# Depthwise convolution of a channel block: three parts of three lags between the projections, or all nine lags in one place

**Trace summary.** How to read it: one execution, slowest core, us unless ns; L and a number is a source line. 1 busy time by engine, 2 the same in 40 slices (tenths; PEclk the granted TensorE clock), 3 DMA queues, 4 the chain that set the end, 5 groups by cost and what they waited for, 6 DMA issues and landing times.

```text
span 1814.1 us, 45741 instructions; the slowest of 8 cores (1805.7 to 1814.1 us)
## 1 busy us (share of the span) xinstructions
PE 1772.7 (98%) x17212; PEld 897.1 (49%) x17212; DVE 1125.5 (62%) x1804; ACT 793.1 (44%) x1411; POOL 446.3 (25%) x508
## 2 busy tenths in 40 slices
PE   5899999999999999999999999999999999999997
PEld 2455545555555544444554454554444455445453
DVE  3236697434787832869642488774276964248786
ACT  5125633323665423653432466542265333236433
POOL 2134401122611032720103261102263010326000
PEclk9999999999999999999999999999999999999999
DMA  8775305386524177920426641416892051751223
GB/s 206 146 160 129 63 1 94 59 169 162 148 42 85 25 163 177 242 48 2 81 52 136 155 127 26 78 29 153 201 243 49 1 82 34 141 118 51 44 36 128
DMA packets 123094, 185.28 MB, mean 102 GB/s; under 512 B 13984, under 2 KB 73504, under 8 KB 119040
## 3 DMA queue, kind: packets, MB, share of 16 engines
q0 software_dynamic: 51888, 116.33, 33.3%
q1 hardware_dynamic: 64656, 60.77, 11.9%
q10 hardware_dynamic: 6336, 5.26, 0.9%
HBM read 208.49 MB, written 20.97 MB: 126 GB/s over the span
## 4 chain that ended last, share of the span: by engine, by line
PE 96%; DMA 2%; DVE 1%; issue 1%; SPq 0%; ACT 0%; DVEq 0%; ACTq 0%; POOLq 0%
PE ps L561 25%; PE ps L468 25%; PE ps L600 25%; PE ps L578 12%; PE ps L491 6%; PE ps L423 1%; PE ps L504 1%; PE ps L547 1%; DMA wr<-w 1%; DMA phases<-phases 1%; PE ps L443 0%; DVE x L1024 0%; PE ps L535 0%; DMA x<-x 0%; DVE slot L1024 0%
## 5 line engine op out<-in xcount | busy, mean ns | idle before, releaser
L468 PE MATMUL ps<-slot,wr 128*128 128x512 bf16 (+3 forms) x2304 | 473.9, 361 | 7.3 <-DMA wr<-w 5.6
L561 PE MATMUL ps<-slot,wr 128*128 128x512 bf16 (+4 forms) x2304 | 480.1, 357 | 0.5 <-DVE rr L1062 0.5
L468 PEld LDWEIGHTS ps<-slot,wr 128*128 128x128 bf16 x2304 | 217.8, 98 | 233.5 <-issue 30.4
L561 PEld LDWEIGHTS ps<-slot,wr 128*128 128x128 bf16 x2304 | 220.7, 98 | 219.5 <-issue 9.1
L1321 POOL DMA_DIRECT2D wr<-w x308 | 166.1, 558 | 649.6 <-PE ps L578 414.9
L1037 DVE SCALAR_TENSOR_TENSOR phases<-tmp,ps 128x512 bf16<-128x512 f32 (+2 forms) x144 | 91.5, 636 | 328.6 <-PE ps L468 248.1
L789 ACT ACTIVATE slot<-ps 128x512 bf16<-128x512 f32 (+4 forms) x288 | 158.2, 551 | 224.7 <-PE ps L561 223.1
L776 ACT ACTIVATE tmp<-ps 128x512 f32<-128x512 f32 (+2 forms) x144 | 80.0, 557 | 384.1 <-PE ps L468 366.5
L578 PE MATMUL ps<-slot,wr 128*128 128x512 bf16 (+3 forms) x1152 | 247.5, 358 | 0.0
L1332 POOL TENSOR_TENSOR cw<-band,prm_sb 128x1152 bf16<-128x1152 f32 x48 | 104.8, 2188 | 579.3 <-PE ps L491 579.1
L1218 DVE TENSOR_TENSOR x<-x,ps 128x512 f32<-128x512 f32 (+1 forms) x288 | 178.0, 624 | 106.4 <-PE ps L600 104.5
(11 more groups left out here) (82 smaller groups left out, 1327.9 us busy)
## 6 DMA issues: line engine op xcount, KB each, us to landing
wr<-w POOLq DMA_DIRECT2D x308, 256.0 KB, 7.6
wr<-wps POOLq DMA_DIRECT2D x48, 256.0 KB, 7.6
vreg<-phases SPq DMA_DIRECT2D x128, 88.0 KB, 6.6
phases<-phases SPq DMA_DIRECT2D x120, 88.0 KB, 2.3
x<-x POOLq DMA_DIRECT2D x8, 1024.0 KB, 20.9
phases<-x SPq DMA_DIRECT2D x6, 1024.0 KB, 16.2
out<-x POOLq DMA_DIRECT2D x6, 1024.0 KB, 5.9
out<-x POOLq DMA_DIRECT2D x6, 768.0 KB, 5.8
```

The lines of the kernel that those rows point to most:

```text
L468: mm = q.matmul(out=o[:, lo:N[c]], lhsT=wr[:, w, k * 128:k * 128 + 128], rhs=hn(g, c)[:, k, lo:], start=(k == 0), stop=(k == NQ - 1))
L561: mm = q.matmul(out=o[:, lo:N[c]], lhsT=wr[:, w, k * 128:k * 128 + 128], rhs=hn(g, c)[:, k, lo:], start=(k == 0), stop=(k == NQ - 1))
```

**Starting point.**

| | us |
|---|---|
| median of 2 runs (lowest to highest) | 1857.45 (1816.61 to 1898.29) |
| the profiled execution's own time | 1815.82 |
| its span on the core shown | 1814.1 |
| spans of the 8 cores | 1805.7 to 1814.1 |
| TensorE matmul busy (PE) | 1772.7, 98% |
| VectorE busy (DVE) | 1125.5, 62% |
| ScalarE busy (ACT) | 793.1, 44% |
| GpSimd busy (POOL) | 446.3, 25% |
| mean granted TensorE clock | 0.996 to 0.998 of full speed |
| chain of waits, share of PE | 96% |

**Reference program.**

```python
CONV_WIDTH = 31
def conformer_conv_branch(h, w_in, dw, dw_b, ln_g, ln_b, w_out):
    p = jnp.einsum('bsd,de->bse', h, w_in)
    a, b, z = jnp.split(p, 3, axis=-1)
    u = a * jax.nn.sigmoid(b)
    u = lax.conv_general_dilated(
        u, dw[:, None, :].astype(u.dtype), window_strides=(1,),
        padding=[(CONV_WIDTH - 1, 0)],
        dimension_numbers=('NWC', 'WIO', 'NWC'),
        feature_group_count=CONV_INNER) + dw_b
    u = layernorm(u, ln_g, ln_b)
    u = jax.nn.silu(u) * jax.nn.silu(z)
    return jnp.einsum('bse,ed->bsd', u, w_out)

# for each layer i: x <- x + Mixer_i(rmsnorm(x, norm_g[i])); one more rmsnorm at the end
```

**Patch.**

`conv` loses its parameter `part`: its waits, then all nine lags, then the signal, are issued in one go, behind the third chunk of the projections. The sums of the block before follow directly. Among the z projections, block 6 stands whole behind the second and block 7 whole behind the fifth, with the sums of block 6 directly behind block 7 instead of one projection later. The other engines' programs are the same.

```diff
--- before.py
+++ after.py
@@ -34,7 +34,6 @@
 NJ = 9
 HC = 8
 GR = 4
-PART = ((0, 1, 2), (3, 4, 5), (6, 7, 8))
 HALF = S // 2
 US = S + HC
 NLAY = 4
@@ -469,31 +468,29 @@
                                   rhs=hn(g, c)[:, k, lo:], start=(k == 0), stop=(k == NQ - 1))
                 mm.then_inc(m_p, 1)
 
-            def conv(g, e, part):
+            def conv(g, e):
                 n, w = conv_no(g), e % 2
                 t, L, _ = layer(g)
                 lo = s_lo(t, L)
-                if part == 0:
-                    q.wait_ge(d_uph[w], 16 * GR * (4 * n + e // 2 + 1))
-                    if t:
-                        q.wait_ge(a_head, 8 * (n - 2) + e + 1)
-                    q.wait_ge(g_cw, 8 * n + e + 1)
-                    if e == 0:
-                        q.wait_ge(v_u, EVICT[("a", g, 1, 2)])
-                        last = SUM_NO[(t, L, 2) if L or t == 0 else (t - 1, 4, 2)]
-                        wait_read(last)
-                        wait_read(last - 1)
-                    else:
-                        q.wait_ge(v_ph, 8 * n + e)
-                for i in PART[part]:
+                q.wait_ge(d_uph[w], 16 * GR * (4 * n + e // 2 + 1))
+                if t:
+                    q.wait_ge(a_head, 8 * (n - 2) + e + 1)
+                q.wait_ge(g_cw, 8 * n + e + 1)
+                if e == 0:
+                    q.wait_ge(v_u, EVICT[("a", g, 1, 2)])
+                    last = SUM_NO[(t, L, 2) if L or t == 0 else (t - 1, 4, 2)]
+                    wait_read(last)
+                    wait_read(last - 1)
+                else:
+                    q.wait_ge(v_ph, 8 * n + e)
+                for i in range(NJ):
                     for r in range(4):
                         for c in range(4):
                             mm = q.matmul(out=ps[3 + r][32 * c:32 * c + 32, lo:S],
                                           lhsT=cw[w][32 * r:32 * r + 32, c * NJ + i, :],
                                           rhs=uph[w][32 * r:32 * r + 32, c, HC - i + lo:HC - i + S],
                                           start=(i == 0), stop=(i == NJ - 1), skip_group_check=True)
-                if part == 2:
-                    mm.then_inc(m_conv, 1)
+                mm.then_inc(m_conv, 1)
 
             def stat(g, e):
                 n = conv_no(g)
@@ -625,32 +622,21 @@
                                 spread(*key)
                         if g in (0, 2) and (e, c) in FOLD_SLOT:
                             fold(g, FOLD_SLOT.index((e, c)))
-                        if (e, c) == (2, 1):
-                            conv(g, 0, 0)
                         if (e, c) == (2, 2):
-                            conv(g, 0, 1)
-                            conv(g, 0, 2)
-                        if e >= 3:
-                            conv(g, e - 2, c)
-                        if e >= 3 and c == 1:
+                            conv(g, 0)
+                        if e >= 3 and c == 2:
+                            conv(g, e - 2)
                             stat(g, e - 3)
                     for i in range(24):
                         c, e = i // 8, i % 8
                         proj_z(g, c, e)
                         if g in (0, 2) and i == 0:
                             fold(g, 15)
-                        if i == 0:
-                            conv(g, 6, 0)
                         if i == 1:
-                            conv(g, 6, 1)
-                            conv(g, 6, 2)
+                            conv(g, 6)
                             stat(g, 5)
-                        if i == 3:
-                            conv(g, 7, 0)
                         if i == 4:
-                            conv(g, 7, 1)
-                            conv(g, 7, 2)
-                        if i == 5:
+                            conv(g, 7)
                             stat(g, 6)
                         if i == 6:
                             stat(g, 7)
```

**After the run.** Change in run time: +3.3%.

The kernel became slower: 1.033 times the time before, 95% interval 1.0277 to 1.0383. The profiled execution took 1870.1 us, where that of before took 1815.8 us. Most of the changed kernel's other runs were longer still, up to 2161.9 us, with the granted clock low on one die or both; the ratio leaves those out.

The account below looks back on a forecast made before the run. TensorE was taken as the bound. Savings of 3.3 us (blocks 1 to 5), 1.0 us (blocks 0, 6, 7) and 0.1 us (sums) made 4.4 us a pass, 26 us for six, from 1815.8 us: 1790 us, range 1780 to 1812 us.

Parts of the forecast that it names:

- That TensorE bounds the kernel: Whole span: TensorE is busy for 98% and holds 96% of the chain of waits, so its savings shorten the span.
- The saving by fewer bursts, 26 us: Convolution and projections on TensorE: fewer short bursts and breaks save 4.4 us a pass, 26 us for six.
- Nothing else should hold it back: Evictions, reordering DMAs, inputs and projection banks keep enough slack, with ScalarE 44% and VectorE 62% busy; no added time.
- The instruction supply as a rival: Bursts of 144 matmuls: 0.89 us stall in each of 48 adds 43 us, giving 1833 us; slower by over 2%: 0.05.

**Why the prediction was wrong.**

**The main cause.** TensorE ran out of instructions. The convolution of a block of channels is 144 matmuls of 32x32, each with a weight load: 288 instructions, run in 1.75 us when gathered. TensorE's stream comes in transfers of 256 instructions, and the next came too late: the engine stood still for up to 5.7 us in the middle of bursts, or in the sums or projections behind them. Those stops sum to 54 to 63 us on every core, against 0.6 to 3.5 us before. That they are of the stream is shown: with 128 more instructions ahead of TensorE's program the stops came 128 instructions earlier in it, in other bursts, still at 187 or 188 modulo 256, and the time stayed at 1.033 of before.

**That TensorE bounds the kernel, so that what it saves or loses is the kernel's: right.** Its matmuls were 98% busy before. It is also what made each stop count.

**The saving by fewer bursts, 26 us: right.** With only four of the nine lags computed, in one burst and in three parts, no such stop appeared, and gathering saved TensorE 26.4 us of busy time, and 18 us of the kernel's time (0.9628 against 0.9729 of before). The close total is in part luck: 78 bursts fewer at 0.23 and 0.1 us each are 18 us in the convolution and 8 us in the projections, and the busy times fell by 13.5 and 12.9 us. The Trainium skill, "TensorEngine Tiling (Array Packing)", section "Key Properties", says that a change of the tiling mode drains TensorE. The times agree with such a cost, about 0.1 us for each break of the projections and 0.23 us for each burst; that it is the drain, no run here shows.

**"Nothing else should hold it back": this is the step that failed.** It put every new wait at nothing. The prediction checked banks, evictions and inputs, and those did stay harmless: on core 6 the waits for VectorE's input were 7.0 us before and 6.1 us after, and 3.3 us for ScalarE were new. What held the change back was the supply of instructions, with 54 to 63 us of stops, and the sum had nothing for it.

**The instruction supply as a rival, priced at 43 us: the right mechanism, mis-sized and given too small a chance.** It was named from one stop of 0.89 us in a burst of the kernel before, and priced as the same stop in each of 48 bursts, net 1833 us. There were 25 to 29 stops a core (of over 0.55 us) for 48 bursts, but they took 2.1 us on average, 54 to 63 us in all. The chance of slower by over 2% was put at 0.05. The rows just ahead of that stop already held a warning:

```profile
709.39 0.89 PE L491 MATMUL ps<-phases,cw 32*32 32x352 bf16 x48
710.21 1.90 PE L561 MATMUL ps<-slot,wr 128*128 128x512 bf16 x8
712.04 1.11 PE L491 MATMUL ps<-phases,cw 32*32 32x352 bf16 x78
```

Two neighbouring bursts, 48 and 96 matmuls with one group of eight z projection matmuls between them, had run short in the kernel before, behind the 78th of the second; the change puts 144 together with nothing between.

**The clock was left out.** Behind a stop of 3.5 us TensorE's granted clock fell from 2.4 to 1.2 GHz for part of the next projections, 0.78 of full speed over 12.3 us. The mean went from 0.997 to 0.985 on the slowest core. As an estimate, at half speed for the missing share that is 2 x 0.015 x 1868 = 56 us at the lower level, against 2 x 0.003 x 1814 = 11 us before; half of the extra 45 us is lost, 22 us.

**The sum.** -26 us by fewer bursts, +54 us by stops (the idle time marked "issue", 56.4 us less 2.4 us, on the slowest core of each), +22 us by the clock: +50 us of the 54.2 us by which the span grew (1814.1 to 1868.3). With the lags in two bursts of 64 and 80 matmuls instead of one, some 10 us were saved and 15 to 18 us went to stops; the kernel took 9 us more than before. With the sums put back to their old place and the nine lags still in one burst the kernel took 1.0285 of before, with 42 to 50 us of stops a core, so that the gathered lags are the main cause; the sums behind them add some 10 us of stops.

**What stays open.** What fixes the moment at which the next transfer begins. It began 2 us (median) after the stream crossed 188 modulo 256, but from 3 us before the crossing to 12 us after it; no position in the stream explains all. The pace of the stream doesn't either: in the changed kernel 11 of some 26 stops a core ended a stretch of 256 instructions that had taken over 5 us of work.

The traces point to the other DMA traffic as a second condition. In the kernel before, the transfer began 0.9 us (median) after the crossing where the traffic was sparse, with packets of other queues under way for less than 0.3 of the 16 DMA engines from 0.5 us before to 3 us after the crossing, and 3.3 us after it where it was dense, over 0.8 (stretches of over 5 us, all cores). In the changed kernel all 56 stretches of under 3 us of work with dense traffic ended in a stop, of 3 us on average, and with sparse traffic 29 of 50 did, of 1.6 us. Dense traffic alone stopped nothing: with four of the nine lags, in one burst, none of 310 stretches with dense traffic ended in a stop. That the traffic delays the transfer is not shown, as no run changed it; once begun, the transfers took no longer than others. So one can say which placements stalled, but can't compute a stop beforehand.

**What to carry to other kernels.**

Count instructions, not only time, when small matmuls are gathered: 288 instructions in 1.75 us often outran the supply, above all while other DMA traffic was dense, while 144 (64 matmuls and the sums) among long projections led to no such stop here. Short bursts between long matmuls cost a change of tiling each, but they also feed the stream; the gain of gathering (0.33 us for each burst removed) is smaller than one stop of 2 us. A stop marked "issue" in a row of the profile before, however small, is the first thing to price when a change makes that place denser.

**What the runs showed of the hardware.**

- TensorE's instructions came in transfers of 16,384 bytes, 256 instructions each, of about 1.0 us. A stopped engine resumed 1.2 to 1.6 us after the landing.
- With 4 to 5 us for 256 instructions, 7 of some 12 stretches a core still ended in a stop (lags in two bursts of 64 and 80 matmuls). In the kernel before, 1.5 of 5.0 stretches of 3 to 4 us did. With four of the nine lags in one burst no stretch was under 5 us, and none did; but over 5 us is no safe mark, as 11 stops a core of the changed kernel stood behind such stretches.
- The transfer of the next instructions began later where more DMA packets of other queues were under way: 3.3 against 0.9 us (medians) after the stream had crossed 188 modulo 256, in the kernel before.
- A stop of 3.5 us was followed by projections at 0.78 of the full clock over 12.3 us, so that it cost 2.7 us more after it had ended.
